# Turning fp32 tiles in TensorE's transposing mode, in an eight-core decoder step

### What is the reference?

```python
def rmsnorm(x, g):
    xf = x.astype(jnp.float32)
    y = xf * lax.rsqrt(jnp.mean(xf * xf, axis=-1, keepdims=True) + EPS)
    return y.astype(x.dtype) * g

def trunk(x, ...):
    for i in range(DEPTH):
        h = rmsnorm(x, norm_mix[i])
        y, state = pool_mixer(h, ...) if i % 2 == 0 else gla_mixer(h, ...)
        x = x + y
        x = x + swiglu(rmsnorm(x, norm_ffn[i]), ffn_w1[i], ffn_w3[i], ffn_w2[i])
    return rmsnorm(x, norm_final), ...
```

### What was edited?

A second helper, `turn32`, issues a TensorE transpose with the identity instead of a matmul, and declares 0.063 us to the scheduler where `mm` declares 0.216 us for the same fp32 turn. Every fp32 transposition uses it: the input, the pooling layers' state, and the final norm but for the first half of the channels of tile 3. For the final norm the weights are spread over a tile `gbc` (each row holds all 1024 weights) by eight fp32 matmuls with a matrix of ones and two ACT copies. DVE takes the turned tile out of PSUM and multiplies by the token's factor and by `gbc` in one instruction; ACT keeps the halves that still go through `dg`.

```diff
+        def turn32(out, in_):
+            k = in_.shape[0]
+            return P.add("pe", lambda e: e.transpose(out, in_, cst[0:k, C_ID:C_ID + k]),
+                         reads=[in_, cst[0:k, C_ID:C_ID + k]], writes=[out], took=128 / 2400.0 + 0.01)
...
# input_steps
-                            mm(pb[:, cc * 128:(cc + 1) * 128], io[:, c * 128:(c + 1) * 128], ident)
+                            turn32(pb[:, cc * 128:(cc + 1) * 128], io[:, c * 128:(c + 1) * 128])
# pool_sample_steps, ctx and turn
-                        mm(pc[:, r0:r0 + nr], STG[part][0:nr, c * 128:(c + 1) * 128], ident[0:nr, 0:nr])
+                        turn32(pc[:, r0:r0 + nr], STG[part][0:nr, c * 128:(c + 1) * 128])
-                    mm(got["u"][:, (c % 4) * 128:(c % 4 + 1) * 128], USc[:, :], ident)
+                    turn32(got["u"][:, (c % 4) * 128:(c % 4 + 1) * 128], USc[:, :])
# pool_out
-                        mm(pb[0:15, cc * 128:(cc + 1) * 128], EC[:, half * 4 + cc, 529:544], ident)
+                        turn32(pb[0:15, cc * 128:(cc + 1) * 128], EC[:, half * 4 + cc, 529:544])
# final_steps
+        gbc = FA.f(1024)
+        one32 = FA.f(128)
...
             def gains():
                 for c in range(NCH):
                     ts1("dve", dg[:, c, :], ident, vcol(V_FIN, c), ALU.mult)
+                memset("dve", one32, 1.0)
+
+            def spread(hf):
+                def s():
+                    pb = banks.get()
+                    for cc in range(4):
+                        mm(pb[:, cc * 128:(cc + 1) * 128], one32, dg[:, hf * 4 + cc, :])
+                    cp("act", gbc[:, hf * 512:(hf + 1) * 512], pb[:, :])
+                    banks.put(pb)
+                return s
             if half == 0:
-                steps.append(Step(gains))
+                steps.extend([Step(gains), Step(spread(0)), Step(spread(1))])
...
-                            mm(pb[:, cc * 128:(cc + 1) * 128], xT[:, c, t0 + x * 128:t0 + (x + 1) * 128], dg[:, c, :])
+                            o_, i_ = pb[:, cc * 128:(cc + 1) * 128], xT[:, c, t0 + x * 128:t0 + (x + 1) * 128]
+                            if t == 3 and hf == 0:
+                                mm(o_, i_, dg[:, c, :])
+                            else:
+                                turn32(o_, i_)
...
-                        if hf == 0:
+                        if t == 3 and hf == 0:
                             act(o_, got[i][:, :], AF.Copy, scale=rs[:, x * 8:x * 8 + 1])
                         else:
-                            ts1("dve", o_, got[i][:, :], rs[:, x * 8:x * 8 + 1], ALU.mult)
+                            stt(o_, got[i][:, :], rs[:, x * 8:x * 8 + 1], gbc[:, hf * 512:(hf + 1) * 512], ALU.mult, ALU.mult)
+                        if hf == 1:
                             dma("sp", y_out[tg * 128:(tg + 1) * 128, :], st)
```

### What does the profiler show before the change?

One profiled execution on the slowest core, in us unless ns is written; L12 is line 12 of the kernel. 1 busy time (PEld: TensorE's weight loads), 2 busy tenths in 40 slices (PEclk: granted clock), 3 DMA queues, 4 the chain that ended last, 5 costly groups with the idle time before them and its releaser, 6 DMA issues.

```text
span 2803.6 us, 40041 instructions; the slowest of 8 cores (2781.6 to 2803.6 us)
## 1 busy us (share of the span) xinstructions
PE 2734.9 (98%) x16152; PEld 1425.1 (51%) x16152; DVE 1602.0 (57%) x2753; ACT 1064.5 (38%) x1750; POOL 386.1 (14%) x479
## 2 busy tenths in 40 slices
PE   6999999999999999999999999999999999999998
PEld 5355555555545555444444555555554555555445
DVE  3767356556676566576457325656667655652333
ACT  4333244434554444333222214443455444433113
POOL 1111101121111011021111110112111101001110
PEclk8899999999999999999999999999999999999999
DMA  7456635787667455555645653678766745345662
GB/s 166 65 69 83 86 48 72 127 118 113 106 116 93 56 70 71 88 68 76 83 60 68 89 66 48 75 123 124 108 109 114 93 55 66 45 61 121 83 83 76
DMA packets 408596, 241.03 MB, mean 86 GB/s; under 512 B 44958, under 2 KB 398654, under 8 KB 408380
## 3 DMA queue, kind: packets, MB, share of 16 engines
q0 software_dynamic: 365936, 181.70, 52.2%
q1 hardware_dynamic: 42044, 56.50, 6.4%
q10 hardware_dynamic: 432, 0.29, 0.1%
HBM read 392.20 MB, written 28.83 MB: 150 GB/s over the span
## 4 chain that ended last, share of the span: by engine, by line
PE 93%; DVE 3%; DMA 3%; ACT 1%; issue 0%; SPq 0%; DVEq 0%; POOL 0%; POOLq 0%
PE ps L570 93%; DVE hT L602 1%; DMA arena<-xin 1%; DMA ngs<-arena 1%; DMA fslot<-ffn_w 0%; DVE xT L602 0%; DMA cst<-consts 0%; ACT hT L585 0%; DVE gb L592 0%; DVE arena L602 0%; ACT arena L585 0%; ACT L585 0%; DVE arena L607 0%; DVE fth L602 0%; ACT rstd L585 0%
## 5 line engine op out<-in xcount | busy, mean ns | idle before, releaser
L570 PE MATMUL ps<-hT,fslot 128*128 128x512 bf16 (+1 forms) x7040 | 1354.2, 350 | 23.0 <-DVE hT L602 16.0
L570 PEld LDWEIGHTS ps<-hT,fslot 128*128 128x128 bf16 x7040 | 631.3, 98 | 691.8 <-DVE hT L602 36.4
L570 PE MATMUL ps<-gb,fslot 128*128 128x512 bf16 (+1 forms) x3376 | 645.7, 349 | 7.9 <-DVE gb L592 5.2
L585 ACT ACTIVATE fth<-ps 128x512 f32<-128x512 f32 (+1 forms) x440 | 232.0, 531 | 846.0 <-PE ps L570 817.4
L592 DVE TENSOR_TENSOR gb<-fth,ps 128x512 bf16<-128x512 f32 (+1 forms) x440 | 266.3, 606 | 476.1 <-PE ps L570 448.6
L622 POOL DMA_DIRECT2D fslot<-ffn_w x270 | 235.0, 872 | 1779.3 <-PE ps L570 1741.3
L570 PEld LDWEIGHTS ps<-gb,fslot 128*128 128x128 bf16 x3376 | 302.2, 98 | 324.3 <-DVE gb L592 6.7
L592 DVE TENSOR_TENSOR xT<-ps,xT 128x512 f32<-128x512 f32 (+1 forms) x576 | 325.8, 606 | 119.9 <-PE ps L570 118.9
L585 ACT ACTIVATE arena<-arena 128x256 bf16<-128x256 f32 (+4 forms) x445 | 213.4, 513 | 368.6 <-DVE arena L602 132.4
L585 ACT ACTIVATE arena<-ps 128x512 f32<-128x512 f32 (+7 forms) x381 | 192.5, 529 | 253.4 <-PE ps L570 232.4
L570 PE MATMUL ps<-hT,gslot 128*128 128x512 bf16 (+1 forms) x1440 | 286.4, 348 | 0.0
(11 more groups left out here) (61 smaller groups left out, 1288.9 us busy)
## 6 DMA issues: line engine op xcount, KB each, us to landing
fslot<-ffn_w POOLq DMA_DIRECT2D x234, 512.0 KB, 7.5
gslot<-gla_w_in POOLq DMA_DIRECT2D x32, 512.0 KB, 8.1
arena<-sg_in SPq DMA_DIRECT2D x64, 256.0 KB
ngs<-arena SPq DMA_DIRECT2D x64, 256.0 KB
fslot<-ffn_w POOLq DMA_DIRECT2D x36, 384.0 KB, 6.7
arena<-xin SPq DMA_DIRECT2D x17, 512.0 KB
y<-arena SPq DMA_DIRECT2D x17, 512.0 KB
gslot<-gla_w_in POOLq DMA_DIRECT2D x32, 256.0 KB, 6.8
```

Source lines behind the costliest of these rows:

```text
L570: return P.add("pe", lambda e: e.matmul(out, lhsT, rhs, start=start, stop=stop), reads=[lhsT, rhs], writes=[out], took=max(k, 128) / 2400. ...
L585: return P.add("act", lambda e: e.activation(out, in_, func, bias=bias, scale=scale), reads=reads, writes=[out], took=took)
```

### What were the times without the change?

| | |
|---|---|
| time, median of 3 runs (lowest, highest) | 2805.36 us (2803.02, 3022.36) |
| the profiled execution's own time | 2805.12 us |
| its span on the slowest core (core 1), and on the fastest | 2803.6 us, 2781.6 us |
| mean granted TensorE clock, core 1 and the fastest core | 0.985, 0.990 |
| TensorE matmuls (PE) busy | 2734.9 us, 98% |
| DVE busy, ACT busy | 1602.0 us (57%), 1064.5 us (38%) |
| GpSimd busy, 16 DMA engines | 386.1 us (14%), mean 86 GB/s |
| granted clock in the first three of 40 slices, then | 0.8, 0.8, 0.8, then 0.9 or more |
| chain that ended last | PE 93%, DVE 3%, DMA 3%, ACT 1% |

### Did it help?

New time over old: 0.9873, so faster.

| | before | after |
|---|---|---|
| time, median (lowest) | 2805.82 us (2803.02) | 2778.62 us (2773.05) |
| ratio to before, 95% interval | | 0.9873 [0.9836, 0.9910] |
| span of the slowest core, of the fastest | 2803.6, 2781.6 us | 2775.8, 2756.2 us |
| TensorE matmuls busy | 2734.9 us | 2702.1 us |
| DVE busy, ACT busy | 1602.0, 1064.5 us | 1609.4, 1054.6 us |

The change made the kernel faster by 27 us, 1.0%, going by the two medians; the ratio says 1.3%, with an interval of 25 to 46 us. Either way it is within 2% and clear of zero. The forecast was 2778 us.

The account below looks back on a forecast made before the run. TensorE, busy for 98% of the span, was taken as the bound. Final norm 12 to 18, pooling layers 7 to 11 and input 7 us summed to 26 to 36 us; 27 was chosen, giving 2778 us, range 2762 to 2797.

Parts of the forecast that it names:

- The price: On TensorE, a transposing turn was bracketed between 0.064 us (bf16 matmul) and 0.117 us (one fp32 record), against 0.234 us plain.
- The final norm: 120 of its 136 transpositions save 14 to 20 us; spreading the weights adds 1.9 us; net 12 to 18 us.
- the tail: At the kernel's end, half of 24 early turns holding TensorE for 5.52 us get short; about 2 us won.
- Moving the scaling to DVE: Final norm, four earlier tiles: scaling goes from ACT to DVE at 0.7 us a half, costing nothing behind FFN work.
- The pooling layers: Their 32 + 16 + 16 small transpositions save 64 x (0.117 to 0.170), 7 to 11 us.
- The input: 136 transpositions could save 27 us, but waits for xin and ACT's copies limit the start; 7 us counted.
- The reorder: Cheaper transpositions reorder the whole schedule, so the forecast stayed at the low end of 26 to 36 us, 27 us.
- The other side: Thinner TensorE work at the start drops the clock from 0.8 to 0.5, stretching busy time by 36 us; near 2815 us.

### Why the forecast time held, and two of its terms did not

**The cause.** The change gains 27 us by the medians (25 to 46 by the ratio) because a turn of a 128 x 128 fp32 tile occupies TensorE for 0.116 us in the transposing mode and 0.231 us as a plain fp32 matmul. With plain matmuls issued in exactly the order of the changed kernel the time is 2810.9 us, that of the kernel before on the same chip (2810.4, ratio 1.0009). With the transposing mode and the old declared durations, so in another order, it is 2775.3 us, as fast as the change. TensorE was busy for 98% of the span and lost 32.8 us of busy time, and the mean span of the cores fell by about as much (over all dies with a granted clock above 0.98 it was 2796.7 us before and 2764.2 with the old declared durations on one chip, and 2765.0 in the runs of the change itself).

**The price: the upper bound was the right one.** The prediction had no row for a turn and bracketed it between a bf16 matmul of 128 columns (0.064 us) and one fp32 record (0.117 us). 24 turns in 2.78 us are 0.116 us: one record of the same length in place of two. The trace shows a halving. The Trainium skill's page "TensorE: Matmul & The Clock Gate" ("Terms") calls the mode four times faster for FP32; the trace does not agree here, it shows a factor of 2.0.

**The final norm: 12 to 18 us forecast, 11 to 14 measured.** At 0.116 us, 120 turns save 13.8 us and spreading the weights costs 1.9, which leaves 12. With only the final norm changed, its stage took 11.6 us less on five of the eight profiled cores and 11.2 in their mean, and the mean span was 14 us shorter; so the term held, at its low end. In the tail, from the start of the last update of `xT` to the end, 14.8 us became 13.5, 1.3 us where 2 were forecast. Moving the scaling to DVE cost nothing, as said: four halves took 2.73 us where DVE's old instruction needed the same 2.7, and behind the FFN they are hidden.

**The pooling layers: 7 to 11 us forecast, 4 to 6 read off.** Between the first FFN product and the last before the final norm the changed kernel gains 4.6 us, part of which is the eight turns of the samples' input (0.9 us); by the ends of the profiled executions, 28.4 less 11.8 for the input alone less 10.6 for the final norm leaves 6. At the measured price the count of 64 turns gives 7.4 us, so the low end of the term was its most. The second layer's 32 turns arrive in full: they lie in three stretches that TensorE all but fills, of which the one with 19 turns went from 98.5 to 96.4 us on every core, 0.11 us each, and all three together gave 3.6 us. The first layer's 32 and the eight of the samples' input lie in a stretch of about 249 us in which TensorE idles for 8.6 us before and 9.8 after; its mean fell by 3.0 us of the 4.6 that 40 turns would give, while the cores of one kernel differ by 6 to 8 us there. So what is missing is missing there, and no run was made for this part alone.

**The input: 7 us forecast, about 13 measured. This is the term that was mis-sized.** The prediction put the saving in TensorE's time at 27 us (136 turns at 0.2) and counted only 7 of them, because at the start the chain waits for loads for 27% and ACT's copies would become the next limit. TensorE's saving was smaller: its turns before the first product, 128 of the 136, went from 36.8 to 22.7 us, 14 less, at 0.11 each. But nearly all of it arrived: its busy time fell by 13.0 us, its idle time stayed at 21 to 22. ACT's copies were no limit worth counting: TensorE waited 0.8 us for them on the slowest core.

With the input's turns alone in the new mode the kernel took 2794.3 beside 2810.4 us, ratio 0.9951, and the first of its 440 gated FFN products was done 14.1 us earlier. What the 7 us left out is that the turns also set when the loads go out, and what they meet on the way. Input buffers come free when a tile has been turned, so shorter turns issue the loads earlier: the load of tile 15, the prompt's last 128 tokens, went out 5.9 us earlier. And it met other traffic. In the kernel before it was issued 2.6 us behind the first of three weight loads and took 9.8 us to be used; in the kernel after it went out 0.7 us ahead of them and took 5.1 us. Holding the weight loads back in the kernel before, with its slow turns kept, brought that wait to 4.9 us and the first product from 81.7 to 75.0 us; the same hold changed nothing in the kernel after (68.3 and 68.2 us). So about half of the 13.4 us at the start is TensorE's shorter work and half is a load that no longer stands behind weights: with the weights out of the way in both kernels, the shorter turns alone brought the first product forward by 6.8 us (6.5 in the mean), and 6.7 us more idle time took the rest of TensorE's 13. That this is the 7 us of the forecast is luck: the forecast took a quarter of 27 us, and the runs show half of 13.

A caution on that split: in the kernel before, the cores with the higher clock at the start also had the shorter wait. Core 4, at 0.90 of full clock over its first 88 us, waited 7.0 us and finished its first product at 73.4 us; core 7, at 0.82, waited 10.3 and finished at 85.4. With the weights held, the three cores at 0.90 or more finished at 72.1 to 74.5 us. The two come together in the rows: on core 1, where TensorE had been idle for 7.6 us, the turn of tile 15 ran at a granted clock of 0.50 (1.2 GHz) and took 3.8 us; on core 4, after an idle time of 1.8 us, it took 2.0 us, and the clock was at 1.00. Up to the first product the clock stood at half for 28 us in the mean of the cores before and for 22 after, so a part of the 13 us may be clock, and no run separates it. With the weights held it stood there for 20 us, so the same holds for the effect of the hold.

**The reorder: feared, and harmless.** The prediction stayed at the low end of its 26 to 36 us because the cheaper declaration would reorder the whole schedule. The order changed in about 60 places, among some 15,500 TensorE matmuls and 5,000 instructions of the other engines. With plain turns in the new order the ratio to the kernel before was 1.0009, 2.5 us, of which the spreading of the weights explains 1.9; with transposing turns in the other order the mean span was 0.8 us below that of the changed kernel. So no effect of the order is seen beyond 1 or 2 us. The low end was near for another reason: the price of a transposing turn was at its upper bound.

**The other side: a falling clock did not come.** The fear was that thinner TensorE work at the start lowers the granted clock and eats the gain. Over the first 88 us it was 0.86 to 0.90 on the cores of the kernel after and 0.82 to 0.90 before. In two short stretches of turns at the end it did not fall either. The windows of the kernel after, over the 24 turns and over the tail's mixture of turns and short matmuls (PE, PEld, DVE, ACT, POOL busy, then the granted clock, DMA share, GB/s):

```profile
2743.20:2746.00 2.80, 2.80 (x26) 2.69 (x25) 2.18 (x4) 0.66 (x2) 0.00 (x0) 1.00 0.21 85
2762.20:2768.00 5.80, 5.80 (x78) 5.79 (x77) 1.08 (x2) 3.36 (x6) 0.00 (x0) 1.00 0.00 0
```

The clock is 1.00 in both, 2.4 GHz. The page "TensorE: Matmul & The Clock Gate" of the Trainium skill ("Part 4: PE-mode transpose") gives about 275 ns for a 128 x 128 bf16 turn in one kernel and says that the full clock does not engage for such turns. The mean length of one fp32 record here is 274 ns, near to that, but it is no price: the records overlap, and 24 of them took 2.78 us, one every 116 ns. On the clock these stretches decide nothing: they are short and follow FFN matmuls at full clock, and no run here shows what a long stretch of turns alone would do.

In sum, the input was forecast at 7 us and gave 13, the pooling layers at 7 to 11 and gave 4 to 6, and the final norm at 12 to 18 and gave 11 to 14. The low ends add up to 26 us, and 27 was chosen; what was too low in one term made up for what was too high in another. The mechanism held (TensorE's price of a turn, passed on where TensorE never idles), and that the total came out so close is in part luck.

### What carries over to other kernels?

Where TensorE is the bound and turns fp32 tiles with the identity, the transposing mode halves the price of each turn, and counting the turns where TensorE never idles gives the gain: 19 turns gave 2.1 us, 32 gave 3.7. Weights that rode along in a scaled identity can move to an instruction of DVE that leaves PSUM anyway, where DVE has idle time; here that cost 1.9 us of TensorE once, to spread the weights. Do not take the waits for loads in a start-up stage as fixed: a shorter use of a buffer issues the next load earlier, and whether a load stands before or behind a burst of weights can be worth as much as the computation that was saved; holding weights back until the input's loads are out gave the kernel before 5 to 6 us on its own.

### What did the runs show of the hardware that was not expected?

- A plain fp32 turn is two records, one every 115 ns (48 in 5.52 us); a transposing one is a single record, one every 116 ns (24 in 2.78 us). The weight loads of both go on beside them (5.54 us beside 5.52, 2.76 beside 2.78).
- A 512 KB input load issued 2.6 us behind the first of three 512 KB weight loads was used after 9.8 us; issued 0.7 us ahead of them, after 5.1 us; and in the first kernel with the weight loads held back, after 4.9 us.
- Declaring a turn 3.4 times as dear as the other version did (0.216 and 0.063 us), in a scheduler that weaves 40,000 instructions by such numbers, changed the order in some 45 places and moved the time by no more than its intervals.
